# Squares of x summed on TensorE for two phases, weights asked for earlier, pieces reordered in the head

### Which function is being tuned?

```python
n = rmsnorm(h, g_mix)                    # x * rsqrt(mean(x*x) + eps) * g
proj = einsum("bsd,dc->bsc", n, w_in)
a_h, a_b, a_c, glu_v, glu_g, gate_a, gate_b = split(proj)
y_a = (a_b * causal_dwconv3(a_c * a_h)) @ w_out_a
u = (glu_v + bv) * sigmoid(glu_g + bg)
v = silu(layernorm(causal_dwconv31(u) + dwb)); y_b = v @ w_pw_b + b_pw
h = h + (sigmoid(gate_a) * y_a + sigmoid(gate_b) * y_b) @ w_o
h = h + SwiGLU(rmsnorm(h))
h = h + sigmoid(rmsnorm(h) @ w_ple_gate) * (p @ w_ple_proj)
out = rmsnorm(h)
```

### Which lines change?

The squares of phases 0 and 1 go to four buffers of their own and are summed by TensorE, four f32 matmuls for each quarter, between the matmuls of gg 0 (`xsum4`); VectorE adds no squares for them. gv 0, gg 1 and gv 1 are all asked for once the second quarter of phase 0 has landed, gg 2 after the first quarter of phase 3, and the next five after its third. The taps are asked for once weight piece 6 has landed. TensorE does pieces 0 and 1 for all four phases before piece 2, and the orders of ScalarE and VectorE follow.

```diff
     xsq = [reg(O_S + 16896 + 4224 * i, 4224).rearrange("p (k t) -> p k t", k=4) for i in range(2)]
+    xsr = xacc + xsq
     scr = reg(O_P + 1000, 64)
...
     s_idn, s_cst, s_mask = sem("s_idn"), sem("s_cst"), sem("s_mask")
+    x_sp = sem("x_sp")
     x_g, x_sq, x_add, x_ss, x_std, x_inv, x_r2 = (sem("x_g"), sem("x_sq"), sem("x_add"), sem("x_ss"), sem("x_std"), sem("x_inv"),
...
-    order = [(0, 0), (0, 1), (1, 0), (1, 1), (0, 2), (1, 2), (2, 0), (2, 1), (2, 2), (0, 3), (1, 3), (2, 3)]
-    order += [(j, h) for j in range(3, NJ) for h in range(NP)]
+    order = [(0, 0), (0, 1), (1, 0), (1, 1), (0, 2), (1, 2), (0, 3), (1, 3)]
+    order += [(j, h) for j in range(2, NJ) for h in range(NP)]
...
             n = nb(j, h)
-            if h == 0:
+            if j and h == 0:
                 e.wait_ge(*loaded(("gg", j)))
...
             for kc in range(16):
+                if j == 0 and h < 2 and kc % 4 == 0:
+                    xsum4(h, kc // 4)
                 if j == 0:
                     e.wait_ge(x_g, 16 * h + kc + 1)
+                if j == 0 and h == 0 and kc == 0:
+                    e.wait_ge(*loaded(("gg", 0)))
                 r = e.matmul(bank[n % 3][:, 0:TP], lhsT=w[:, kc, :], rhs=xg[:, kc, h, :], start=(kc == 0), stop=(kc == 15))
...
+        def xsum4(h, q):
+            e.wait_ge(x_sq, 4 * h + q + 1)
+            for k in range(4):
+                r = e.matmul(bank[6 + h][:, 0:TP], lhsT=ones, rhs=xsr[q][:, k, :], start=(q == 0 and k == 0), stop=(q == 3 and k == 3))
+            r.then_inc(x_sp, 1)
         def xsum(h):
-            e.wait_ge(x_add, 3 * h + 3)
-            if h >= 2:
-                e.wait_ge(x_std, h - 1)
+            e.wait_ge(x_add, 3 * (h - 2) + 3)
+            e.wait_ge(x_std, h - 1)
             mm(e, bank[6 + h % 2][:, 0:TP], [(ones, xacc[h % 2][:, k, :]) for k in range(4)]).then_inc(x_ss, 1)
...
-        for h in range(2):
-            gg(0, h)
-            xsum(h)
-            gv(0, h)
+        gg(0, 0)
+        gg(0, 1)
+        gv(0, 0)
+        gv(0, 1)
         gg(1, 0)
...
         gg(0, 2)
-        xsum(2)
         gv(0, 2)
         gg(1, 2)
+        xsum(2)
         gv(1, 2)
-        for h in range(3):
-            gg(2, h)
+        gg(0, 3)
+        gv(0, 3)
         xsum(3)
-        for h in range(3):
-            gv(2, h)
-        for j in range(3):
-            gg(j, 3)
-            gv(j, 3)
+        gg(1, 3)
+        gv(1, 3)
         e.wait_ge(x_std, 4)
-        for j in range(3, NJ):
+        for j in range(2, NJ):
             for h in range(NP):
...
                 conv_b(0)
-            conv_b(j - 2)
+            if j >= 3:
+                conv_b(j - 2)
         conv_b(6)
...
-        e.wait_ge(d_x[0][2], 16)
+        e.wait_ge(d_x[0][1], 16)
+        for i in range(3):
+            load()
+        e.wait_ge(d_x[3][0], 16)
         load()
-        for h in (1, 2):
-            e.wait_ge(d_x[h][2], 16)
+        e.wait_ge(d_x[3][2], 16)
+        for i in range(5):
             load()
-            e.wait_ge(d_w[2 * h], 16)
-            load()
-        e.wait_ge(d_x[3][2], 16)
-        load()
-        load()
-        e.wait_ge(d_x[3][3], 16)
-        load()
-        load()
...
         e.wait_ge(x_g, 64)
-        e.wait_ge(x_ss, 4)
+        e.wait_ge(x_ss, 2)
         for i in range(4):
...
             e.wait_ge(d_x[h][q], 16)
-            if q == 0:
-                if h >= 2:
-                    e.wait_ge(x_ss, h - 1)
+            if h < 2:
+                if h:
+                    e.wait_ge(x_sp, q + 1)
+                out = xsr[q]
+            elif q == 0:
+                e.wait_ge(x_sp, 8)
                 out = xacc[h % 2]
             else:
-                n = 3 * h + q - 1
+                n = 3 * (h - 2) + q - 1
                 if n >= 2:
...
         def xstd(h):
-            e.wait_ge(x_ss, h + 1)
+            if h < 2:
+                e.wait_ge(x_sp, 4 * h + 4)
+            else:
+                e.wait_ge(x_ss, h - 1)
             e.activation(out=rq[:, h, :], in_=bank[6 + h % 2][:, 0:TP], func=AF.Sqrt, bias=epsr, scale=1.0 / D).then_inc(x_std, 1)
...
         xstd(0)
+        xsquare(1, 3)
+        xstd(1)
         table(1, AF.Sigmoid)
-        xsquare(1, 3)
         sig_b(0, 0)
-        table(2, AF.Sqrt)
-        xsquare(2, 0)
-        xsquare(2, 1)
-        xstd(1)
-        table(3, AF.Sigmoid)
         sig_b(0, 1)
         sig_b(1, 0)
+        xsquare(2, 0)
         sig_b(1, 1)
-        xsquare(2, 2)
-        xsquare(2, 3)
+        for q in range(1, 4):
+            xsquare(2, q)
+        table(2, AF.Sqrt)
+        for q in range(2):
+            xsquare(3, q)
+        xstd(2)
+        table(3, AF.Sigmoid)
+        xsquare(3, 2)
+        sig_b(0, 2)
+        xsquare(3, 3)
+        sig_b(1, 2)
         table(4, AF.Sqrt)
-        xsquare(3, 0)
-        xsquare(3, 1)
-        xstd(2)
+        xstd(3)
         table(5, AF.Sigmoid)
-        sig_b(0, 2)
-        sig_b(1, 2)
-        xsquare(3, 2)
-        xsquare(3, 3)
-        sig_b(2, 0)
-        sig_b(2, 1)
-        table(6, AF.Sqrt)
-        xstd(3)
-        table(7, AF.Sigmoid)
-        sig_b(2, 2)
-        for j in range(3):
-            sig_b(j, 3)
-            umask(j)
+        sig_b(0, 3)
+        sig_b(1, 3)
         e.wait_ge(x_inv, 4)
...
         e.wait_ge(x_g, 64)
-        for j in range(3, NJ):
+        for j in range(2, NJ):
             for h in range(NP):
                 sig_b(j, h)
+                if j == 2 and h == 1:
+                    umask(0)
+                    umask(1)
             umask(j)
...
                 evict_b(0)
-            evict_b(j - 2)
+            if j >= 3:
+                evict_b(j - 2)
         evict_b(6)
...
-            n = 3 * h + q - 1
+            n = 3 * (h - 2) + q - 1
             e.wait_ge(x_sq, 4 * h + q + 1)
...
-        def xpart(h, q):
-            xgain(h, q)
-            if q:
-                xadd(h, q)
         for q in range(4):
-            xpart(0, q)
+            xgain(0, q)
         for q in range(3):
-            xpart(1, q)
+            xgain(1, q)
         xinv(0)
         gate_b(0, 0)
-        xpart(1, 3)
-        glu(0, 0)
-        xpart(2, 0)
-        xpart(2, 1)
+        xgain(1, 3)
         xinv(1)
         gate_b(0, 1)
+        glu(0, 0)
         glu(0, 1)
         gate_b(1, 0)
+        xgain(2, 0)
         gate_b(1, 1)
-        xpart(2, 2)
-        xpart(2, 3)
+        xgain(2, 1)
+        xadd(2, 1)
         glu(1, 0)
+        xgain(2, 2)
+        xadd(2, 2)
         glu(1, 1)
-        xpart(3, 0)
-        xpart(3, 1)
+        xgain(2, 3)
+        xadd(2, 3)
+        xgain(3, 0)
+        xgain(3, 1)
+        xadd(3, 1)
         xinv(2)
         gate_b(0, 2)
+        xgain(3, 2)
         glu(0, 2)
+        xadd(3, 2)
         gate_b(1, 2)
+        xgain(3, 3)
         glu(1, 2)
-        xpart(3, 2)
-        xpart(3, 3)
-        for h in range(3):
-            gate_b(2, h)
-        for h in range(3):
-            glu(2, h)
+        xadd(3, 3)
         xinv(3)
-        for j in range(3):
-            gate_b(j, 3)
-            glu(j, 3)
-        for j in range(3, NJ):
+        gate_b(0, 3)
+        glu(0, 3)
+        gate_b(1, 3)
+        glu(1, 3)
+        for j in range(2, NJ):
             for h in range(NP):
...
                 e.dma_start(out=xT[:, h, 4 * q:4 * q + 4, :], in_=x_d[:, h, 4 * q:4 * q + 4, :]).then_inc(d_x[h][q], 16)
+        e.wait_ge(d_w[6], 16)
         e.dma_start(out=tab, in_=tab_d.rearrange("p (g e) -> p g e", g=32)).then_inc(d_tab, 16)
-        e.wait_ge(x_ss, 4)
+        e.wait_ge(x_ss, 2)
         for j in range(NJ):
```

### What did one profiled run look like?

The page is one execution under the profiler, slowest core; times in us unless marked ns, Lnnn a source line. Parts: engine busy times, 40 slices in busy tenths (PEclk is TensorE's granted clock), DMA queues, the critical chain, the costliest instruction groups (busy, mean ns, idle before and its releaser), DMA issues.

```text
span 1872.6 us, 26106 instructions; the slowest of 8 cores (1865.4 to 1872.6 us)
## 1 busy us (share of the span) xinstructions
PE 1821.0 (97%) x9526; PEld 939.3 (50%) x9526; DVE 645.7 (34%) x1000; ACT 354.0 (19%) x598; POOL 532.2 (28%) x562
## 2 busy tenths in 40 slices
PE   4999999999999999999999999999999999999996
PEld 3888556544444444444444444444444444444665
DVE  6522355422222221234213321322232132224677
ACT  5323002111111113320000000000000000026555
POOL 1577512111211124441221122012112211247332
PEclk9999999999999999999999999999999999999998
DMA  9644545433344339776345433634543454331413
GB/s 245 119 82 71 94 70 97 91 72 68 68 85 92 72 70 194 153 119 119 56 89 90 66 72 68 102 57 72 98 68 72 76 90 68 68 68 19 84 68 113
DMA packets 60364, 165.80 MB, mean 89 GB/s; under 512 B 8912, under 2 KB 23376, under 8 KB 60240
## 3 DMA queue, kind: packets, MB, share of 16 engines
q0 software_dynamic: 36720, 133.71, 41.9%
q1 hardware_dynamic: 23520, 30.42, 5.3%
HBM read 285.14 MB, written 8.39 MB: 157 GB/s over the span
## 4 chain that ended last, share of the span: by engine, by line
PE 88%; SPq 7%; DMA 2%; DVE 2%; issue 1%; ACT 0%; DVEq 0%; POOLq 0%; ACTq 0%
PE bank L394 58%; PE bank L598 16%; PE bank L579 6%; PE bank L647 5%; SPq L1354 5%; PE bank L427 2%; SPq L1348 2%; DMA big<-wflat 1%; DMA big<-x_ph 1%; DVE big L1295 1%; DMA big<-big 0%; DVE big L1300 0%; ACT big L1048 0%; DVE big L1314 0%; SPq L1338 0%
## 5 line engine op out<-in xcount | busy, mean ns | idle before, releaser
L394 PE MATMUL bank<-big 128*128 128x512 bf16 (+6 forms) x6308 | 1249.4, 358 | 18.5 <-DMA big<-wflat 9.3
L394 PEld LDWEIGHTS bank<-big 128*128 128x128 bf16 (+1 forms) x6308 | 622.2, 99 | 623.0 <-issue 26.5
L598 PE MATMUL bank<-big 128*128 128x512 bf16 x1408 | 318.3, 379 | 1.3 <-DVE big L1254 1.3
L703 POOL DMA_DIRECT2D big<-wflat x253 | 139.0, 555 | 360.5 <-PE bank L394 306.5
L819 POOL TENSOR_TENSOR big<-big 128x512 f32<-128x512 f32 x88 | 111.2, 1263 | 446.8 <-ACT big L1002 446.8
L598 PEld LDWEIGHTS bank<-big 128*128 128x128 bf16 x1408 | 137.7, 98 | 167.6 <-issue 1.7
L1002 ACT ACTIVATE big<-big 128x512 f32<-128x512 f32 x88 | 55.4, 629 | 785.7 <-DVE big L1267 785.7
L1279 DVE TENSOR_TENSOR big<-big,bank 128x512 f32<-128x512 f32 x192 | 132.0, 688 | 168.7 <-PE bank L394 168.6
L1270 DVE TENSOR_TENSOR big<-bank,big 128x512 bf16<-128x512 f32 x88 | 60.9, 692 | 243.1 <-PE bank L394 232.6
L1267 DVE TENSOR_TENSOR big<-bank,big 128x512 f32<-128x512 f32 x88 | 60.9, 692 | 233.3 <-PE bank L598 233.1
L647 PE MATMUL bank<-big 128*128 128x384 bf16 (+1 forms) x768 | 119.0, 308 | 1.2 <-DVE big L1279 1.2
(11 more groups left out here) (106 smaller groups left out, 786.9 us busy)
## 6 DMA issues: line engine op xcount, KB each, us to landing
big<-wflat POOLq DMA_DIRECT2D x254, 512.0 KB, 7.0
big<-x_ph SPq DMA_DIRECT2D x16, 528.0 KB, 20.7
big<-x_res SPq DMA_DIRECT2D x16, 512.0 KB, 4.3
out<-big SPq DMA_DIRECT2D x8, 768.0 KB, 3.5
big<-big SPq DMA_DIRECT2D x128, 16.5 KB, 3.9
big<-big SPq DMA_DIRECT2D x128, 16.0 KB, 3.1
out<-big SPq DMA_DIRECT2D x4, 512.0 KB, 3.6
big<-taps SPq DMA_DIRECT2D x1, 576.0 KB, 34.8
```

Source lines behind the costliest of these rows:

```text
L394: r = e.matmul(out, lhsT=l, rhs=rh, start=(i == 0), stop=(i == n - 1))
L598: r = e.matmul(bank[tt][:, :], lhsT=w[:, kc, :], rhs=hg(kc)[:, half[tt]], start=(kc == 0), stop=(kc == 15))
L703: e.dma_start(out=slots[SLOT_OF[i]], in_=w_d[:, i * SLOT:(i + 1) * SLOT]).then_inc(d_w[SLOT_OF[i]], 16)
```

### How fast was the old version?

| | |
|---|---|
| time, median of 3 runs | 1869.53 us (1869.15 to 1869.6) |
| the profiled execution: its own time | 1874.2 us |
| its span, slowest core | 1872.6 us (the cores: 1865.4 to 1872.6 us) |
| TensorE busy | 1821.0 us, 97% |
| VectorE, ScalarE, GpSimd busy | 645.7, 354.0, 532.2 us |
| TensorE in 0 to 60 us, and in 60 to 100 us | 34.2 us and 39.5 us busy |
| mean granted clock, by core | 0.992 to 0.995 |

### What happened to the run time?

Run time stayed within half a per cent, up by 0.39%.

The changed kernel is slower: its time over that of the kernel before is 1.0039, with a 95% interval of 1.0022 to 1.0056. The ratio rests on its two runs of 1875.66 and 1880.0 us, since in its other five the cores of one die had a lower granted clock (mean 0.84 to 0.96 of full), while the cores of the other die had median spans of 1871.7 to 1874.7 us there, against 1867.2 and 1866.9 us of the two dies in the profile before. The kernel before took 1870.02 us in the same comparison (median of 7). The forecast was 1866.6 us, and its upper end 1870.5 us.

What follows compares the result with a forecast made beforehand. TensorE was taken to set the time, waiting in the first 46 us for DMA and x. Piece 3 1.5 us earlier and the 1.81 us convolution wait gone gave about 3 us: 1866.6 us, from 1862.0 to 1870.5.

Steps and rivals of the forecast that it cites:

- What bounds the head: First 46 us: TensorE sets the time and waits for DMA and for x to be prepared; DMA engines nearly full.
- The wait for gv 1 goes: Before gv 1's second stretch: the 7.35 us wait for weights and most of 2.7 us behind it go.
- The added f32 sums fit in waiting time: Phases 0 and 1: 12 f32 matmuls added to each, 12 to 16 us more TensorE work, nearly all in waiting time.
- The three weights push phase 1 back by 2 to 3 us: Head: weights asked for in one go delay phase 1 by 2 to 3 us; its gg 0 done near 33 us.
- VectorE is in the way for 4 + 3 us: Ahead of phase 3's last quarter: gain and reciprocal in line; TensorE idles some 4 us in gg 0, 3 before.
- The sum: Head: piece 3 starts near 83.7 us instead of 85.2, 1.5 us won; whole kernel about 3 us faster.
- The regrouping of u starts 6 us earlier and takes 1.81 us away: Before the convolution: regrouping of u starts some 6 us earlier, which takes away the wait of 1.81 us.
- The way to the other side: Head: three weights starve phase 1 of x, extra matmuls at low clock; 4 to 5 us later, 1871 us; slower 0.17.

### Why was the prediction wrong?

The forecast was 1866.6 us, about 3 us faster; the changed kernel measured 1.0039 of the kernel before (1.0022 to 1.0056), slower. The main cause is the new order on TensorE, which puts VectorE's line in front of phases 2 and 3: TensorE now waits there four times for VectorE's gains. With the old order put back and everything else of the change kept, the kernel measured 1.0009 (0.9999 to 1.0020). The last of the head's three pieces (0 to 2, each 16 matmuls of `gg` and 16 of `gv` for each phase) was then done, so that piece 3 could start, at 86.9 instead of 90.7 us (85.15 before).

The forecast foresaw these waits. What failed in it are three terms of the head: x of phase 1 came later than it had, the slower clock behind VectorE's waits was put at nothing, and the loss at the waits was put too low. A fourth, the gain at the convolution, had the wrong mechanism.

- **What bounds the head.** The forecast said that TensorE waits for DMA and for x to be prepared until 46 us. True, but not the whole: VectorE's line was already close to TensorE behind that, and the change moved TensorE onto it. With the new order kept and only the gains put first on VectorE, piece 3 started at 88.3 us and the kernel measured 1.0012 (1.0001 to 1.0022). With the adds of phases 2 and 3 cut to a quarter of their columns besides, it started at 81.0 us, and the kernel measured 0.9994 (0.9983 to 1.0004).
- **The wait for gv 1 goes.** Right: 7.35 us before, none after. But it was no gain that could be kept. In the kernel before with the new loads alone, the wait turned into waits for x in phase 1 (1.59 and 3.71 us on one core) and a low clock; it measured 1.0000 (0.9990 to 1.0010).
- **The added f32 sums fit in waiting time.** Right. A version with three of every four of them left out started piece 3 at 90.9 us, no earlier than the changed kernel's 90.7, and measured 1.0031 (1.0017 to 1.0044). In the old order this is less sure: piece 3 started at 86.9 us with these sums and the new loads and at 85.7 us with the new loads alone, but the two versions differ in the order of the first two phases as well.
- **The three weights push phase 1 back by 2 to 3 us.** Under-sized. On the eight cores its last quarter came 4.0 to 6.4 us later (at 31.6 to 32.7 us, where it had been squared from 26.3 to 28.4 us on before). gg 0 of phase 1 was done at 36.2 us on core 4, not at 33, and pieces 0 and 1 of two phases at 47.0, not near 44: 3.0 us of the miss. With the old loads put back the last quarter of phase 1 landed by 27.0 us again on core 4. The last three quarters of phase 1 came 5 us apart (22.8, 27.6 and 32.6 us) while the three weights were in flight, and those up to 19.1 us had come 1.6 to 2.1 us apart. The Trainium skill says the same ("DMA: Bandwidth & Descriptors", Issuing engines are not separate DMA queues): transfers started by different engines run on the same DMA engines and interleave. This trace agrees.
- **VectorE is in the way for 4 + 3 us.** The mechanism was right. The waits themselves were 3.4 and 2.7 us, but with the matmuls between them at the pace of the gains the two groups lost 8.6 us, 1.3 us more than the 7.3 us that the forecast had left beside the work (39.7 us less 32.4). What the sum left out is what the waits do to the clock. Behind them 16 matmuls took 3.30 us instead of 1.96, the next 16 took 2.33, and a row of 16 matmuls and a sum took 4.81 instead of 3.74. From start to start that is 1.3, 0.4 and 1.1 us, together 2.7 us, more than at full pace; the granted clock averaged 0.83 and 0.84 of full from 50 to 60 and from 60 to 70 us, between its two levels of 1.2 and 2.4 GHz. The Trainium skill's page "TensorE: Matmul & The Clock Gate" (Part 1) has the low level as the default state, which activity releases; the rows agree. The forecast had priced exactly this for the kernel before, 2.7 us behind the wait for gv 1, and not for the waits that it foresaw in the changed one.
- **The sum.** Piece 3 was forecast at 83.7 us and started at 90.7, on core 4 as in the median. Of the 7.0 us, 3.0 come from the late phase 1, 2.7 from the low clock and 1.3 from the longer loss at VectorE's waits.
- **The regrouping of u starts 6 us earlier and takes 1.81 us away.** Wrong in mechanism. It started 1.8 us later (81.6 us, median of the cores, where it was 79.9), and the wait before the convolution is gone because TensorE came there 5.5 us later. The 1.81 us are also the duration of a DMA in the chain; TensorE's own wait behind it was 1.50 us on that core, the slowest, and 0.75 us in the median of the cores.
- **The way to the other side.** It named starvation of phase 1 and the extra matmuls at the low clock, for 4 to 5 us. The starvation is there; leaving extra matmuls out won nothing; the low clock that counted struck behind VectorE's waits.

The head is 5.5 us later and the wait of the convolution is shorter by 0.75 us, which makes 4.8; the median core's span grew by 4.6 us in the two profiles (1866.9 to 1871.5). The rest of the measured difference is in the slowest core's waits at other places (5.19 us at 387 us in the profiled execution), which differ from run to run; that the change has a part in them is not shown. Nor was it tried how much small adds alone would win in the old order.

### What carries over to other kernels?

- A piece of work that a reordering postpones may be what covers the next engine's line. List what that engine does between two needs of TensorE, in order, and add it up: here, in phase 3, a reciprocal, two gates, a gain, a glu and an add, 6.0 us together (60.60 to 66.58 us), stood in front of the last gain that TensorE needed.
- Moving work off VectorE in phases where it waits for DMA anyway freed nothing here in the phases where it is the limit. The adds taken away were those of phases 0 and 1; those that counted were in phases 2 and 3.
- Price every wait of TensorE with the slower matmuls behind it: here waits of 2.17 and 2.51 us, after shorter ones, cost 1.7 and 1.1 us more in clock.

### What did the runs show of the hardware?

- More work can be free for a reason beyond filling a gap. With 24 f32 matmuls (10.7 us at the high level) left out, 32 bf16 matmuls behind the last sum of phase 1 took 4.94 us on core 6, against 3.80 us on the same core of the changed kernel, and nothing was won in the head.
- Three weight pieces of 512 KB in flight beside x made the quarters of x land 5 us apart (22.8, 27.6, 32.6 us), while the DMA share stayed near 1.0 (0.99 between 30 and 40 us). In the kernel before, with one weight piece asked for beside x at 14.35 us, the gain of the third quarter of phase 1 started at 23.39 us on core 6; with the three it started at 27.33 us on the same core, 4 us later.
